# Six of TensorE's expert jobs written out ahead of its loop

## The diff under test

Jobs 0 to 5 are emitted one behind the other by a Python loop, with constant job numbers in their waits. The hardware loop then begins with job 6 and makes as many rounds as are left: one for these inputs. The last job and the other engines stay as they were.

```diff
             pe.wait_ge(routed, 1)
             n_over = pe.value_load(over[0:1, 0:1], min_val=0, max_val=MAX_OVER)
-            with pe.Fori(0, n_over + LAST) as j:
+            for j in range(LAST - 1):
+                job(j)
+            with pe.Fori(LAST - 1, n_over + LAST) as j:
                 job(j)
             job(n_over + LAST, last=True)
```

## What the kernel has to compute

```python
def moe_ffn(h, w_router, w_gate, w_up, w_down):
    logits = (h @ w_router).astype(jnp.float32)
    top_logit, top_idx = lax.top_k(logits, TOP_E)          # 2 of 8
    gates = jax.nn.softmax(top_logit, axis=-1)
    combine = jnp.sum(jax.nn.one_hot(top_idx, N_EXP, dtype=jnp.float32) * gates[..., None], axis=-2)
    out = jnp.zeros_like(h)
    for e in range(N_EXP):
        out = out + combine[..., e:e + 1].astype(h.dtype) * swiglu(h, w_gate[e], w_up[e], w_down[e])
    return out                  # swiglu: (silu(h @ w_gate) * (h @ w_up)) @ w_down, 1024 -> 3584 -> 1024
```

## Where the time went without the edit

| what | value |
|---|---|
| time, median of 2 runs | 1482.43 us (1480.73 to 1484.14) |
| profiled execution | 1486.74 us, span 1484.6 us |
| PE (TensorE matmul) busy | 1387.6 us, 93% of the span, 20204 instructions |
| chain that ended last | PE 92%, issue 6%, DVE 1% |
| idle time of PE ahead of line 2401 | 85.2 us, all put down to "issue", 33 waits, longest 5.6 us |
| DMA over the span | 440.03 MB, mean 296 GB/s |
| DMA queue q8, instructions | 173 packets, 2.83 MB |

### One profiled run, no edit

How to read it: one execution, slowest core, us unless ns; L and a number is a source line. 1 busy time by engine, 2 the same in 40 slices (tenths; PEclk the granted TensorE clock), 3 DMA queues, 4 the chain that set the end, 5 groups by cost and what they waited for, 6 DMA issues and landing times.

```text
span 1484.6 us, 43940 instructions
## 1 busy us (share of the span) xinstructions
PE 1387.6 (93%) x20204; PEld 986.0 (66%) x20204; DVE 346.8 (23%) x724; ACT 327.2 (22%) x633; POOL 58.8 (4%) x106
## 2 busy tenths in 40 slices
PE   9999999999999987997998799799879987999997
PEld 8878888887776664664666466555646665666665
DVE  6785655576850000000000000000000000000111
ACT  6676434456640000000000000100000000001002
POOL 1102000011130000000000000000000000000100
PEclk9999999999999998998999999989989999999999
DMA  9437756464469997998799699879959987998991
GB/s 347 148 107 256 244 190 197 143 203 138 137 261 408 383 355 275 383 402 312 285 378 373 233 384 401 313 285 383 401 217 368 388 316 292 384 402 317 407 399 43
DMA packets 140286, 440.03 MB, mean 296 GB/s; under 512 B 7438, under 2 KB 11712, under 8 KB 140096
## 3 DMA queue, kind: packets, MB, share of 16 engines
q1 hardware_dynamic: 135952, 423.69, 75.6%
q0 software_dynamic: 3344, 10.61, 2.3%
q10 hardware_dynamic: 800, 2.76, 0.5%
HBM read 426.01 MB, written 11.01 MB: 294 GB/s over the span
## 4 chain that ended last, share of the span: by engine, by line
PE 92%; issue 6%; DVE 1%; DMA 0%; ACT 0%; DVEq 0%; SPq 0%
PE bank L2401 59%; PE bank L1777 7%; PE bank L1782 7%; PE bank L1778 7%; PE bank L2403 3%; PE bank L2459 2%; PE bank L1973 1%; PE bank L2054 1%; PE bank L2045 0%; PE bank L2244 0%; PE bank L2030 0%; PE bank L1818 0%; PE bank L2161 0%; PE bank L2379 0%; PE bank L2038 0%
## 5 line engine op out<-in xcount | busy, mean ns | idle before, releaser
L2401 PE MATMUL bank<-ring,xg 128*32 128x256 f32 (+1 forms) x9216 | 620.4, 361 | 85.2 <-issue 85.2
L2403 PE MATMUL bank<-ring,xg 128*32 128x256 f32 (+1 forms) x3072 | 613.7, 360 | 1.6 <-issue 1.6
L2401 PEld LDWEIGHTS bank<-ring,xg 128*32 128x32 f32 x9216 | 395.1, 112 | 271.3 <-issue 96.6
L2403 PEld LDWEIGHTS bank<-ring,xg 128*32 128x32 f32 x3072 | 337.8, 112 | 23.9 <-issue 23.3
L2401 PE MATMUL bank<-ring,m_ht 128*32 128x256 f32 x4032 | 308.4, 390 | 0.0
L2403 PE MATMUL bank<-ring,m_ht 128*32 128x256 f32 x1344 | 307.0, 389 | 0.0
L2401 PEld LDWEIGHTS bank<-ring,m_ht 128*32 128x32 f32 x4032 | 184.6, 113 | 106.3 <-issue 0.2
L1706 DVE TENSOR_TENSOR m_hh<-m_sg,bank 128x512 f32<-128x512 f32 (+1 forms) x32 | 21.0, 655 | 851.8 <-PE bank L2403 851.8
L887 ACT ACTIVATE m_sg<-bank 128x512 f32<-128x512 f32 (+1 forms) x32 | 18.3, 570 | 729.0 <-PE bank L2403 729.0
L2403 PEld LDWEIGHTS bank<-ring,m_ht 128*32 128x32 f32 x1344 | 150.9, 113 | 0.0
L1777 PE MATMUL bank<-w_hi,xt_hi 128*128 128x512 f32 (+3 forms) x384 | 147.2, 388 | 0.0
(11 more groups left out here) (337 smaller groups left out, 969.8 us busy)
## 6 DMA issues: line engine op xcount, KB each, us to landing
ring<-in_od_w_gate_e_dram SPq DMA_DIRECT2D x112, 1024.0 KB, 10.9
ring<-in_od_w_up_e_dram SPq DMA_DIRECT2D x112, 1024.0 KB, 10.5
ring<-in_od_w_down_e_dram SPq DMA_DIRECT2D x112, 1024.0 KB, 11.9
raw<-in_od_w_qkv_dram SPq DMA_DIRECT2D x12, 1024.0 KB, 5.1
raw<-in_ev_w_gate_dram SPq DMA_DIRECT2D x11, 1024.0 KB, 5.1
raw<-in_ev_w_up_dram SPq DMA_DIRECT2D x11, 1024.0 KB, 5.2
raw<-in_ev_w_down_dram SPq DMA_DIRECT2D x11, 1024.0 KB, 5.1
raw<-in_ev_w_in_dram SPq DMA_DIRECT2D x6, 1024.0 KB, 15.1
```

Source lines behind the costliest of these rows:

```text
L2401: pe.matmul(B[bank][32 * g:32 * g + 32, c0:c0 + n], tokens(g), w[:, n * q:n * q + n], start=first, stop=last, tile_position=(0, 32 * g))
L2403: return pe.matmul(B[bank][96:P, c0:c0 + n], tokens(q), w[:, 3 * n:4 * n], start=first, stop=last, tile_position=(0, 96))
```

## Expected

The prediction took TensorE to bound the expert stage. Six jumps removed at 10.9 us each, 66 us in all, were to bring 1482.43 us down to 1417 us, between 1407 and 1436 us.

## On the chip

New time over old: 0.948, so faster.

The changed kernel takes 1404.03 us (median of 2 runs, 1402.36 to 1405.71) against 1482.43 us: a ratio of 0.948, 95% interval 0.945 to 0.951, or 78 us less. The forecast was 1417 us with 1407 to 1436 us, so the direction held and the gain was larger than the range allowed for.

What follows compares the result with a forecast made beforehand.

Steps and rivals of the forecast that it cites:

- backward jump: At the ends of jobs 0 to 5 TensorE stands still 5.04 and 2.62 us, then half clock; six removed save 66 us.
- The second reading: Last job, start to its gap at 1449.31: 89.8 us; a job behind a jump: 100.7 us; difference 10.9 us per jump.
- The first reading: At a job's end, gaps of 5.04 and 2.62 us plus about 4.1 us lost at half clock: 11.8 us per jump.
- The late gaps: Smaller gaps late in each job, 1.33 and 2.50 us among them, would stay, since first and last job show such gaps.
- The feared turn: Straight code fetched too slowly beside the weight stream: about 32 us in each of six jobs, near 1610 us; slower 0.02.
- The room in the weight stream: In the expert stage DMA must deliver a job's 44 MB at 361 GB/s and moves 421 GB/s when asked.
- Instruction traffic: Over the program it barely grows from 2.83 MB, about what 40,000 instructions need, since each round was already fetched anew.

## Review

### Why the gain was right in direction and too small in size

**The main cause is the backward jump, as forecast.** The prediction said that TensorE bounds the experts' stage and that each of six backward jumps of its loop stops it. In the trace of the kernel before, every jump has a gap of 5.0 to 5.6 us, 2.5 to 2.8 us of work and a second gap of 2.6 to 2.8 us; of the work between and behind the gaps, 6.2 to 8.4 us ran at a granted clock of 0.50 (1.2 of 2.4 GHz). Against the same pieces in the changed kernel a jump cost 12.26 us, and six cost 73.6 us of the 80.7 us by which the spans differ. The 7.9 us of gaps per jump are idle. Most of the other 4.3 us is work at half clock after TensorE had stood still: 7.3 us of it per jump in the mean, which loses half, 3.6 us. The remaining 0.7 us was not told apart.

With two jobs in the loop's body, so with two jumps instead of six, the kernel took 1424.85 us, beside 1484.68 us with six jumps and 1404.03 us with none, and had the pair of gaps behind jobs 1 and 3 alone. The numbers of its first six jobs came from a register, which rules out the strongest rival, that a round's register-valued waits cost the time.

**What the gap is.** TensorE waits for its own instructions. They come over a DMA queue in packets of 16,384 bytes, and the trace has the time of each packet. In the kernel before, all 34 gaps in the experts' stage (1.2 to 5.6 us long) end 1.3 to 1.7 us after such a packet has landed. The two gaps of one jump, 694.17 to 699.21 and 701.98 to 704.60 us, hold the transfer of one packet each (packets, MB, share):

```profile
q8 instruction: 1, 0.02, 1.3%
```

```profile
q8 instruction: 1, 0.02, 2.2%
```

A jump also makes packets come again. Five rounds of the loop, 565.69 to 1232.31 us, took 100 packets, 20 a round; two written-out jobs, 561.71 to 800.76 us, took 35, so 17.5 each:

```profile
q8 instruction: 100, 1.64, 1.0%
```

```profile
q8 instruction: 35, 0.57, 1.0%
```

Over the whole program the queue moved 173 packets with six jumps, 163 with two and 159 with none. The Trainium skill, "Runtime: NRT & Kernel Launch", section "Instruction fetch mechanics", says that blocks of 16 KB are fetched in sequence and that a taken branch to a block not held forces a fetch before the engine goes on. The traces agree, with a first gap of 4.75 to 5.6 us beside the full weight stream and of 3.1 to 3.8 us beside half of it.

**The size of a jump was read too low.** This is the first of two steps that failed. The prediction had two readings, 11.8 us from the gaps and the half clock and 10.9 us from comparing the last job, which no jump precedes, with a job behind a jump; it used the second, six times 10.9 us, which is 65.4 us (written as 66). The trace gave 12.26 us. The second reading measured from the job's start to the first of the small gaps that each job has near its end, where its matmuls are 128 columns wide, and took that gap for a fixed place. It is not: in the job behind the jump it opened 3.8 us into the 128-column matmuls, in the last job 5.2 us into them. The 1.4 us between them was taken off every jump, 8 us in six. A place on the engine's own program, the first transposes of the hidden rows, would have been a sound mark. The first reading would have given about 1412 us, still 8 us above what was measured.

**The late gaps did not stay.** This is the second step that failed. The prediction kept the small gaps late in each job, since first and last job have them too, and so put their share of the gain at nothing. They stay in kind, but not in size. In jobs 1, 3 and 5 the last of the three fell from 2.5 us to 0.8 to 1.0 us, and the clock no longer dropped behind it. The late part of a job (from its first 128-column matmul to its last hidden transposes) fell from 22.9 to 20.3 us there, and by 0.2 to 0.8 us in the others; with the last job that gave 11.7 us that were not in the sum.

The cause is where the instructions lie. The loop has one body at one place, so all its rounds have the same gaps; written out, the copies lie at different places, and every second one is better off. A copy takes about 17.5 packets, so each lies half a packet further on than the one before it. An estimate from the counts: a job is about 4,480 matmuls and weight loads, or 256 to a packet, and half a packet is 128. When the written-out jobs were moved by 128 instructions, with narrow filler matmuls ahead of them, the long and short late parts swapped between odd and even jobs (1411.41 us, of which 6.1 us are the filler). When the loop of the kernel before was moved by as many, the late part fell to 20.0 us in all seven jobs, and the second gap of every jump vanished, with one packet less per round (95 in five rounds), which made the jump 7.3 us. So 128 instructions of shift, without writing out anything, brought the kernel to 1447.14 us (ratio 0.975, 0.972 to 0.979).

The late gaps are instructions that come late too: in the kernel before with half of the weight stream left out (1424.17 us) they nearly vanished, and the late part took about 16 us. There the packets of the late part follow each other 3.4 to 5.4 us apart; beside the full stream the two ahead of the second and third late gap came 6.1 to 6.3 us apart. In the kernel before the gaps stand where the matmuls are 128 columns wide, four of them in 0.11 us instead of 0.21 us with 256 columns, so that a packet's worth is used up sooner. The middle of a job, where they are mostly 256 wide, took 53.57 us in every kernel. The Trainium skill, same page and section, calls the cost of a block's boundary mostly hidden; here it was hidden in the wide matmuls only.

**What worked against the gain** was small and not foreseen: job 0 and the last job need 33.1 and 33.5 us for their first gate and up (from the job's start to its first transposes) instead of 31.2 us, together 4.2 us. All four kernels of the experiments have the same pause in both jobs (33.3 to 33.6 us), among them the loop of before moved in the program and the loop with half of the weight stream, so it does not belong to the written-out code; its cause stays open.

**The feared turn did not come.** The strongest way to a slower kernel was that straight code is fetched too slowly throughout. The middle of each job is equal to 0.01 us in both kernels. The room in the weight stream was there as well: the DMAs moved 374 GB/s over the job from 679.97 to 800.76 us, where 361 GB/s were asked for. Instruction traffic, which was to grow a little, fell from 2.83 to 2.61 MB, because the jumps had fetched packets again.

The sum then is 65.4 us forecast for the jumps (6 x 10.9), 8.2 us too little on them, 11.7 us from the late parts, and 4.2 us lost: 81.1 us.

### What to carry to other kernels

A hardware loop whose body is thousands of instructions long can pay at every backward jump on the engine that sets the end: here 7.3 to 12.3 us, of which the part at half clock does not show as idle time. Two jobs per round already saved 60 us of the 78 to 81 us, with less code. Before writing a loop out, it is worth moving its body by half an instruction packet (128 instructions here) and looking at the gaps again, and when two stretches are compared for a price, both ends should be places in the program and not gaps.

### What the runs showed of the hardware that was not expected

- The place of the same loop in the program, 128 instructions further on, was worth 37 us of 1485 us, after 5.7 us for the filler that moved it.
- A full weight stream of about 400 GB/s delays TensorE's instructions even in straight code: a job's late part took 22.9 us beside it and about 16 us beside half of it.
- A standstill costs more than its length. With the loop moved, the granted clock was 0.50 in 2.9 to 5.8 us of the work behind each jump's gap of 4.8 to 5.3 us; behind a gap of 0.8 us in the late part it stayed at 1.00.
- An engine that waits for instructions shows only as "issue" in the profile. The instruction queue's packets tell it from other waits: here the gaps ended 1.3 to 1.7 us after a packet had landed.
